# Layer norms whose inverse root comes from a logarithm, with the centring split between two engines and one clear of semaphores at the end

**Profiler page.** One profiled execution on the slowest core, in us unless ns is written; L12 is line 12 of the kernel. 1 busy time (PEld: TensorE's weight loads), 2 busy tenths in 40 slices (PEclk: granted clock), 3 DMA queues, 4 the chain that ended last, 5 costly groups with the idle time before them and its releaser, 6 DMA issues.

```text
span 746.0 us, 14148 instructions; the slowest of 8 cores (739.3 to 746.0 us)
## 1 busy us (share of the span) xinstructions
PE 689.5 (92%) x5341; PEld 665.3 (89%) x5341; DVE 503.7 (68%) x884; ACT 372.9 (50%) x718; POOL 297.9 (40%) x412
## 2 busy tenths in 40 slices
PE   3989999999999999979899999789599999999991
PEld 3989999999988999869899988788599999999991
DVE  3755756677667764656567776777789999857515
ACT  4346444444254354412365656544398878745312
POOL 0027322222013333112267766525769766640033
PEclk9999999999999999989799999899799999999996
DMA  8979896776749889529766865611356565337401
GB/s 236 264 219 184 241 247 211 203 226 212 210 126 302 233 274 277 175 67 234 249 196 172 257 142 203 209 31 53 148 173 191 175 192 176 113 114 265 132 2 58
DMA packets 74071, 137.88 MB, mean 185 GB/s; under 512 B 8780, under 2 KB 50284, under 8 KB 74004
## 3 DMA queue, kind: packets, MB, share of 16 engines
q1 hardware_dynamic: 64708, 103.16, 46.2%
q0 software_dynamic: 9296, 33.82, 16.0%
HBM read 112.98 MB, written 23.96 MB: 184 GB/s over the span
## 4 chain that ended last, share of the span: by engine, by line
PE 68%; POOL 9%; DVE 9%; issue 6%; DMA 4%; ACT 3%; SPq 1%; POOLq 0%; DVEq 0%; ACTq 0%
PE C_ps_all L146 10%; PE C_ps_all L148 9%; PE C_ps_all L147 9%; POOL B_p_lo L1725 7%; PE A_ps_t L520 4%; PE A_ps_a L146 4%; PE A_ps_a L148 4%; PE A_ps_a L147 4%; PE A_ps_b L146 4%; PE A_ps_b L147 3%; PE A_ps_b L148 3%; DMA A_x_raw<-x_prev 2%; PE A_ps_s L532 2%; PE A_ps_s L533 2%; DMA A_qu_raw<-w_qu 2%
## 5 line engine op out<-in xcount | busy, mean ns | idle before, releaser
L146 PE MATMUL C_ps_all<-C_x_hi,C_u_hi 128*128 128x266 f32 x352 | 101.8, 289 | 8.4 <-POOL C_x_lo L2240 8.4
L148 PE MATMUL C_ps_all<-C_x_hi,C_u_lo 128*128 128x266 f32 x352 | 101.5, 288 | 0.0
L147 PE MATMUL C_ps_all<-C_x_lo,C_u_hi 128*128 128x266 f32 x352 | 101.3, 288 | 0.0
L1422 PE MATMUL B_ps_l<-B_qa,B_ka 128*128 128x258 f32 (+2 forms) x256 | 74.6, 312 | 3.5 <-DMA B_qb<-B_mrow 2.2
L1725 POOL TENSOR_TENSOR B_p_lo<-B_p,B_p_hi 128x516 fp32r<-128x516 f32 x45 | 61.0, 1358 | 39.2 <-ACT B_p_hi L1538 39.2
L146 PE MATMUL A_ps_a<-A_x_hi,A_wk_hi 128*128 128x256 f32 (+1 forms) x256 | 74.6, 291 | 1.0 <-DVE A_kst L888 1.0
L146 PEld LDWEIGHTS C_ps_all<-C_x_hi,C_u_hi 128*128 128x128 f32 x352 | 67.5, 192 | 8.8 <-issue 8.8
L146 PE MATMUL A_ps_b<-A_wv_hi,A_x_hi 128*128 128x264 f32 (+1 forms) x240 | 70.0, 292 | 3.9 <-DVE A_wv_lo L855 2.0
L148 PE MATMUL A_ps_a<-A_x_hi,A_wk_lo 128*128 128x256 f32 (+1 forms) x256 | 72.8, 284 | 0.0
L147 PE MATMUL A_ps_a<-A_x_lo,A_wk_hi 128*128 128x256 f32 (+1 forms) x256 | 72.7, 284 | 0.0
L1213 POOL DMA_INDIRECT A_cache<-cache_k,A_idx x32 | 31.9, 997 | 101.6 <-PE A_ps_t L520 68.7
(11 more groups left out here) (311 smaller groups left out, 2284.6 us busy)
## 6 DMA issues: line engine op xcount, KB each, us to landing
C_u_raw<-w_up_t SPq DMA_DIRECT2D x44, 512.0 KB, 4.6
C_wd_raw<-w_down_t SPq DMA_DIRECT2D x16, 704.0 KB, 5.9
sc_v<-A_vst SPq DMA_DIRECT2D x12, 768.0 KB
sc_k<-A_kst SPq DMA_DIRECT2D x16, 512.0 KB, 4.2
A_x_raw<-x_prev SPq DMA_DIRECT2D x7, 1024.0 KB
B_va<-sc_v SPq DMA_DIRECT2D x8, 768.0 KB, 7.0
B_vl<-sc_v SPq DMA_DIRECT2D x8, 768.0 KB, 8.9
B_ka<-sc_k SPq DMA_DIRECT2D x16, 256.0 KB
```

The costliest lines, as they stand in the source:

```text
L146: nc.tensor.matmul(out, a_hi, b_hi, start=first, stop=False)
L147: nc.tensor.matmul(out, a_hi, b_lo, start=False, stop=False)
L148: return nc.tensor.matmul(out, a_lo, b_hi, start=False, stop=last)
L1422: nc.tensor.matmul(out, ka[b][:, keys], qa[:, h, cols], start=True, stop=False, skip_group_check=True)
```

**Timings so far.**

| what | value |
|---|---|
| time, median of 3 runs | 750.34 us (747.96 to 752.88) |
| the profiled execution's own time | 747.89 us |
| its span, slowest core | 746.0 us |
| spans of the 8 cores | 739.3 to 746.0 us |
| mean granted TensorE clock of the cores | 0.968 to 0.980 of full speed |
| TensorE matmul busy | 689.5 us (92%) |
| VectorE, ScalarE, GpSimd busy | 503.7, 372.9, 297.9 us |

**Computes.**

```python
def _layer_norm(x, g, b):
    xf = x.astype(jnp.float32)
    mu = jnp.mean(xf, axis=-1, keepdims=True)
    var = jnp.mean(jnp.square(xf - mu), axis=-1, keepdims=True)
    y = (xf - mu) * lax.rsqrt(var + LN_EPS) * g.astype(jnp.float32) + b.astype(jnp.float32)
    return y.astype(x.dtype)

# in _layer
    mix = jnp.einsum('btd,de->bte', jnp.concatenate([att, pool], axis=-1), w_out)   # w_out 1024x1024
    x1 = _layer_norm(ALPHA * x + mix, ln1_g, ln1_b)
    ff, new_conv = _conv_ffn(x1, conv_buf, w_up, b_up, w_conv, b_conv, w_down)      # 1024 -> 2x2816 -> 1024
    x2 = _layer_norm(ALPHA * x1 + ff, ln2_g, ln2_b)
```

**Patch.**

- The norm's inverse root: ScalarE takes a logarithm of the variance and then an exponential with a scale of -0.5, in place of the square root; VectorE's reciprocal is gone, and the Newton step stays. ScalarE, no longer VectorE, copies the mean out of PSUM. The table that holds both functions is loaded by an instruction of its own where the square root's was loaded, and the tables of the exponential (start of stage A) and of the GELU (third round of the up projection) are loaded by hand too.
- Centring: GpSimd subtracts the mean from chunks 0 to 5, VectorE from chunks 6 and 7 while ScalarE makes the inverse root.
- The first chunk of the first norm: VectorE writes its fine value to another buffer without waiting for ScalarE's high part, and takes its low part itself. TensorE starts with the products of the first chunk that need the high part alone.
- The sums over the width: TensorE takes chunk 6 ahead of what GpSimd has added.
- The semaphores of all stages are cleared by one call at the end, with one barrier; before there was one of each for every stage and one for what the stages share.

```diff
-    def __init__(self, nc, ctx, tag, at, end, banks=None):
-        self.nc, self.ctx, self.tag, self.at, self.end, self.sems = nc, banks or ctx, tag, at, end, []
-        ctx.callback(self.clear)
+    def __init__(self, nc, ctx, tag, at, end, home=None):
+        self.nc, self.ctx, self.tag, self.at, self.end = nc, ctx, tag, at, end
+        self.sems = home.sems if home else []
+        if home is None:
+            ctx.callback(self.clear)
...
-        m = Mem(nc, ctx, "A", keep["at"], keep["end"], banks)
+        m = Mem(nc, banks, "A", keep["at"], keep["end"], keep["mem"])
...
+            nc.scalar.preload_act_table_set("exp_and_others")
...
-    ADDED = 6
+    ADDED, BY_POOL = 6, 6
...
+        fine_0 = sq[:, 0, :]
...
             def gathered_sums(L):
 
                 pe.wait_ge(s["x_added"], was["x_added"] + (ADDED - 1) * (L + 1))
-                nc.tensor.matmul(ps[:, SUMS[L][1], 0:T], share[:, :], x_acc[:, :], start=True, stop=False)
+                nc.tensor.matmul(ps[:, SUMS[L][1], 0:T], share[:, :], x_acc[:, :], start=False, stop=False)
                 pe.wait_ge(s["sq_added"], was["sq_added"] + (ADDED - 1) * (L + 1))
-                nc.tensor.matmul(ps[:, SUMS[L][2], 0:T], share[:, :], sq_acc[:, :], start=True, stop=False)
+                nc.tensor.matmul(ps[:, SUMS[L][2], 0:T], share[:, :], sq_acc[:, :], start=False, stop=False)
 
             def sums(L, n):
                 pe.wait_ge(s["less_done"], was["less_done"] + DC * L + n + 1)
-                mean_sum = nc.tensor.matmul(ps[:, SUMS[L][1], 0:T], share[:, :], xr[:, n, :], start=False, stop=n == DC - 1)
+                mean_sum = nc.tensor.matmul(ps[:, SUMS[L][1], 0:T], share[:, :], xr[:, n, :], start=n == ADDED, stop=n == DC - 1)
                 if n == DC - 1:
                     mean_sum.then_inc(s["mean_done"], 1)
                 pe.wait_ge(s["sq_done"], was["sq_done"] + DC * L + n + 1)
-                last = nc.tensor.matmul(ps[:, SUMS[L][2], 0:T], share[:, :], sq[:, n % 4, :], start=False, stop=n == DC - 1)
+                last = nc.tensor.matmul(ps[:, SUMS[L][2], 0:T], share[:, :], sq[:, n % 4, :], start=n == ADDED, stop=n == DC - 1)
                 if n == DC - 1:
                     last.then_inc(s["moments"], 1)
 
                 if n == HEAD:
                     first_sum(L)
                 if n == DC - 1:
+                    sums(L, ADDED)
                     gathered_sums(L)
-                    for c in range(ADDED, DC):
-                        sums(L, c)
+                    sums(L, DC - 1)
...
             pe.wait_ge(s["u_lo_done"], was["u_lo_done"] + EARLY)
-            for c in range(DC):
-                pe.wait_ge(s["x_lo_done"], was["x_lo_done"] + c + 1)
+            pe.wait_ge(s["x_hi_done"], was["x_hi_done"] + 1)
+            for n in range(EARLY):
+                nc.tensor.matmul(ps[:, n % UR, 0:T], u_hi[:, n % UR, 0, :], x_hi[:, 0, :], start=True, stop=False)
+                nc.tensor.matmul(ps[:, n % UR, 0:T], u_lo[:, n % UR, 0, :], x_hi[:, 0, :], start=False, stop=False)
+            pe.wait_ge(s["x_lo_first"], was["x_lo_first"] + 1)
+            for n in range(EARLY):
+                nc.tensor.matmul(ps[:, n % UR, 0:T], u_hi[:, n % UR, 0, :], x_lo[:, 0, :], start=False, stop=False)
+            for c in range(1, DC):
+                pe.wait_ge(s["x_lo_done"], was["x_lo_done"] + c)
...
-            def load_root():
-
-                act.wait_ge(s["share_set"], was["share_set"] + 1)
-                nc.scalar.activation(warm[:, :], share[:, 0:1], ACT.Sqrt)
+            def load_log():
+                nc.scalar.preload_act_table_set("natural_log_exp_and_others")
 
             def take_root(L):
                 act.wait_ge(s["mean_done"], was["mean_done"] + L + 1)
                 nc.scalar.activation(t1[:, :], ps[:, SUMS[L][1], 0:T], ACT.Square).then_inc(s["mean_sq"], 1)
+                nc.scalar.activation(mean[:, :], ps[:, SUMS[L][1], 0:T], ACT.Copy).then_inc(s["mean_ready"], 1)
                 act.wait_ge(s["var_ready"], was["var_ready"] + L + 1)
-                nc.scalar.activation(root[:, :], var[:, :], ACT.Sqrt).then_inc(s["root_ready"], 1)
+                nc.scalar.activation(root[:, :], var[:, :], ACT.Ln).then_inc(s["log_ready"], 1)
+                act.wait_ge(s["log_ready"], was["log_ready"] + L + 1)
+                nc.scalar.activation(inv[:, :], root[:, :], ACT.Exp, scale=-0.5).then_inc(s["root_ready"], 1)
...
+                if n == 2:
+                    nc.scalar.preload_act_table_set("gelu_apprx_tanh_and_others")
...
+                rows = fine_0 if (L, n) == (1, 0) else xr[:, n, :]
+                nc.vector.scalar_tensor_tensor(xr[:, n, :], rows, ALPHA, ps[:, y_bank(DC * L + n), 0:T], ALU.mult, ALU.add)\
...
             def scale_rows(L):
 
                 dve.wait_ge(s["mean_sq"], was["mean_sq"] + L + 1)
-                nc.vector.tensor_copy(mean[:, :], ps[:, SUMS[L][1], 0:T]).then_inc(s["mean_ready"], 1)
                 dve.wait_ge(s["moments"], was["moments"] + L + 1)
                 nc.vector.scalar_tensor_tensor(var[:, :], ps[:, SUMS[L][2], 0:T], EPS, t1[:, :], ALU.add, ALU.subtract).then_inc(s["var_ready"], 1)
+                dve.wait_ge(s["mean_ready"], was["mean_ready"] + L + 1)
+                for c in range(BY_POOL, DC):
+                    nc.vector.tensor_tensor(xr[:, c, :], xr[:, c, :], mean[:, :], ALU.subtract).then_inc(s["late_centred"], 1)
                 dve.wait_ge(s["root_ready"], was["root_ready"] + L + 1)
-                link(nc.vector.reciprocal(inv[:, :], root[:, :]))
                 link(nc.vector.tensor_tensor(t1[:, :], inv[:, :], var[:, :], ALU.mult))
                 link(nc.vector.scalar_tensor_tensor(t1[:, :], t1[:, :], -0.5, inv[:, :], ALU.mult, ALU.mult))
                 link(nc.vector.scalar_tensor_tensor(inv[:, :], t1[:, :], 1.5, inv[:, :], ALU.add, ALU.mult))
 
             def scaled(L, c):
-                dve.wait_ge(s["centred"], was["centred"] + DC * L + c + 1)
+                if c < BY_POOL:
+                    dve.wait_ge(s["centred"], was["centred"] + BY_POOL * L + c + 1)
+                else:
+                    dve.wait_ge(s["late_centred"], was["late_centred"] + (DC - BY_POOL) * L + c - BY_POOL + 1)
                 nc.vector.tensor_tensor(xr[:, c, :], xr[:, c, :], inv[:, :], ALU.mult).then_inc(s["scaled"], 1)
 
             def fine(c):
 
+                if c == 0:
+                    dve.wait_ge(s["scaled"], was["scaled"] + 1)
+                    nc.vector.tensor_scalar(fine_0, xr[:, 0, :], norm[:, 0, 0:1], norm[:, 1, 0:1], ALU.mult, ALU.add).then_inc(s["x_fine"], 1)
+                    return
                 dve.wait_ge(s["x_hi_done"], was["x_hi_done"] + c + 1)
                 nc.vector.tensor_scalar(xr[:, c, :], xr[:, c, :], norm[:, 0, c:c + 1], norm[:, 1, c:c + 1], ALU.mult, ALU.add)\
                     .then_inc(s["x_fine"], 1)
...
             scale_rows(0)
             scaled(0, 0)
-            for c in range(DC):
+            fine(0)
+            scaled(0, 1)
+            dve.wait_ge(s["x_fine"], was["x_fine"] + 1)
+            dve.wait_ge(s["x_hi_done"], was["x_hi_done"] + 1)
+            nc.vector.tensor_tensor(x_lo[:, 0, :], fine_0, x_hi[:, 0, :].bitcast(F32), ALU.subtract).then_inc(s["x_lo_first"], 1)
+            for c in range(1, DC):
...
             def centre(L):
                 pool.wait_ge(s["mean_ready"], was["mean_ready"] + L + 1)
-                for c in range(DC):
+                for c in range(BY_POOL):
                     nc.gpsimd.tensor_tensor(xr[:, c, :], xr[:, c, :], mean[:, :], ALU.subtract).then_inc(s["centred"], 1)
...
             centre(0)
-            for c in range(DC):
+            for c in range(1, DC):
                 pool.wait_ge(s["x_fine"], was["x_fine"] + c + 1)
                 nc.gpsimd.tensor_tensor(x_lo[:, c, :], xr[:, c, :], x_hi[:, c, :].bitcast(F32), ALU.subtract).then_inc(s["x_lo_done"], 1)
```

More of the change, by code:

```diff
@@ L148, in three_passes, with stage_project @@
     return nc.tensor.matmul(out, a_lo, b_hi, start=False, stop=last)
-def stage_project(nc, io, sc, keep, ctx):
+def stage_project(nc, io, sc, keep):
     RQ, FIRST_PIECES = 7, 2
@@ L331, in stage_project @@
         spent += [(s[n], TAUS // 2) for n in ("folded", "folds_in", "cv_hi_done", "cv_lo_done", "qk_done", "st_half", "st_done")]
+        spent += [(s["tops_done"], TAUS // 8), (s["parts_done"], CHUNKS // 2)]
         spent += [(s[n], TAUS) for n in ("t_done", "kt_hi_done", "kt_lo_done")]
@@ L1216, in stage_project, with stage_attention @@
         return Stage(sync, tensor, scalar, vector, gpsimd)
-def stage_attention(nc, io, sc, keep, ctx):
+def stage_attention(nc, io, sc, keep):
     PAIRS = TILES // 2
@@ L1260, in stage_attention @@
     with ExitStack() as banks:
-        m = Mem(nc, ctx, "B", keep["at"], keep["mix_at"], banks)
+        m = Mem(nc, banks, "B", keep["at"], keep["mix_at"], keep["mem"])
```

(22 more changed lines are left out.)

**Forecast.** TensorE bounds most of the kernel, but the change acts where a serial ScalarE, VectorE and GpSimd chain sets the time. Terms 1.3 + 3.0 + 1.5 = 5.8 us take 750.3 to 744.5 us, range 740.5 to 748.5.

**Effect.** The change made the kernel a little faster: the median went from 750.13 to 745.9 us. On 750.13 us that is 4.6 us (3.3 to 5.9). The prediction had said 744.5 us.

The account below looks back on a forecast made before the run.

Parts of the forecast that it names:

- The step on the norm's chain: Either norm: reciprocal (1.83 us) and mean copy (0.43) leave, one ScalarE operation (0.43) enters; 1.8 us, less up to 0.7.
- the 1.3 forecast: Second norm, up to the output: the shorter serial chain saves 1.3 us.
- The step on the first norm: First norm: TensorE starts some 3.5 us earlier, waits about 1 us, chunk 6's order gives 0.4; 3.0 us counted.
- second wait: First norm, after the first chunk's nine products: TensorE waits about 1 us for the second chunk's low part.
- What the prediction said of the clock: After the first norm: granted clock averaged 0.75 from 530 to 540; its slow part moves earlier with TensorE's start, without vanishing.
- The step at the end: After the last vector operation, 5.7 us nearly idle: three of four clears and barriers go; 1.5 us, the least certain term.
- The feared slowdown: Hand table loads in both chains, split centring delaying VectorE beyond the reciprocal, no end gain: about 752 us; over 1% slower 0.03.

Follow-up runs that it names:

- a second kernel: Changed kernel with four closing clears of semaphores, a barrier each, and chunk 6 summed after what GpSimd added, both put back; 746.79 us.

**Why the prediction held, and which of its terms did not.**

The change replaced the norms' square root and reciprocal by a logarithm and an exponential, shared the centring between GpSimd and VectorE, let VectorE make the first chunk's low part, moved one sum and merged the closing clears of semaphores into one. It was forecast to take 5.8 us off 750.3 (1.3 in the second norm, 3.0 in the first, 1.5 at the end), to 744.5 us; the kernel took 745.9 us, at a ratio of 0.9939 (0.9922 to 0.9956). In the traces the stretches gave 1.03 us in the second norm, 3.03 in the first and 0.70 at the end. The total is near the forecast in part by luck, as the steps below show.

**The main cause of the gain.** TensorE resumes earlier after the first norm, and without running dry again. Counted from the start of ScalarE's square of the mean, its first up product came after 6.79 us instead of 8.81, and the first up block was ready to be copied after 17.20 us instead of 19.39. Together with the sum that was moved ahead (0.84 us) this is 3.03 of the 4.81 us by which the changed stretches of the trace became shorter. The second norm gave 1.03 us, the merged clears 0.70.

**Which parts carry it.** With the first chunk's low part put back on GpSimd and TensorE waiting for it, TensorE started 1.40 us later; the copy came 1.41 us later in the mean, but 0.8 us later on four cores and 2.0 on the other four, so that this price is a rough one. With all eight centrings on GpSimd, TensorE started 0.99 us earlier but then ran dry for 0.6 us; the copy came 1.52 us later and the second norm ended 0.47 us later. With the square root and the reciprocal put back, the copy came 0.40 us later and the second norm ended 0.55 us later. The three losses at the copy overlap, as they add up to 3.3 us where the whole difference is 2.19. The logarithm, first in the change's name, is thus a small part of the gain.

**The step on the norm's chain: one loss foreseen, one left out.** The prediction counted 1.8 us for the reciprocal and the copy of the mean, and took off up to 0.7 because VectorE's two centrings might end after the exponential. The inverse root is ready only 0.48 us sooner. The exponential ends 1.63 us sooner than the reciprocal did (3.51 us after the start of the square of the mean before, 1.88 now), not 1.8, as the copy of the mean had held up the square root by 0.24 us and not by its 0.43 (the square root started 1.23 us after the square of the mean, the logarithm starts after 0.99). Of these 1.63 us 0.61 go to the wait for the two centrings, as foreseen, and 0.54 to the Newton step, which takes 2.68 us instead of 2.14. That second loss was not in the sum. The missing reciprocal alone does not make it: with all eight centrings on GpSimd, and the reciprocal gone as well, the Newton step took 2.14 us as before the change. It came with the two centrings on VectorE, behind which every one of the three operations took longer than alone: 0.77 to 0.97 us while GpSimd was centring, and 0.44 us when GpSimd's centring was cut to one column, where the inverse root was ready after 3.29 us. With the square root and the reciprocal put back behind the two centrings the Newton step took 1.73 us, since GpSimd had got on with its centring during the reciprocal. So the 1.80 us of the reciprocal were worth 0.90 at the inverse root. The Trainium skill's page "SBUF — State Buffer", section "Who interferes with whom", says that a VectorE operation with two SBUF inputs and a GpSimd operation that reads SBUF exclude each other, and that the one that comes second waits for the other to finish; the 0.77 to 0.97 us beside GpSimd against 0.44 us without it agree with that. At the end of the second norm 1.03 us arrive of the 1.3 forecast, because GpSimd also ends sooner and the scalings behind it run more freely: eight take 3.19 us instead of 3.74.

**The step on the first norm: the sum right, the way there not.** The prediction let TensorE start 3.5 us earlier, then made it wait about 1 us for the second chunk's low part, added 0.4 us for the moved sum, and arrived at 3.0 us (its terms make 2.9). In the trace the moved sum gave 0.84 us and the start 2.02 us, 1.40 of them by the first low part. Beside that part the 3.5 us would have needed about 2.1 us from the norm's chain, and 0.62 came. And there was no second wait: the nine products of the first chunk ran at half clock, 2.1 us in all, and the low part was complete only 0.06 us before the product that reads it began. These errors cancelled in the sum, and that is luck, since the wait was no small term. With a wait of 0.9 us put into just this place, the copy came after 19.38 us, as late as before the change: the granted clock stayed at 0.50 until at least 14.2 us after the start of the square of the mean, instead of 11.7 at most in the changed kernel (13.0 in a second kernel without the wait). Such a wait took the whole gain of the 2.02 us, and not 1 us of it. What the prediction said of the clock held: the slow part moved with the start and did not vanish, as 0.50 lasted 4.1 to 5.4 us from TensorE's start before and 3.6 to 4.9 us after.

**The step at the end: oversized.** Of the nearly idle 5.7 us after VectorE's last operation, 1.5 us were put down to three of four clears and their barriers. The trace of the kernel before shows three clears and not four, of 0.24, 0.61 and 0.09 us, and the one clear that is left takes 0.87 us, nearly as long as the three. So two barriers went and hardly any clearing: from the landing of the last store to the end it was 2.67 us on every core before and 1.90 after, 0.77 us less, and 2.67 again when the clears were kept apart. The larger part of the stretch is the store, which landed 2.70 to 3.18 us after VectorE's last operation before and 2.85 to 3.18 us after.

**The feared slowdown did not come.** Had the table loads by hand fallen into the chains, each would have added its 1.28 us. In the trace the load ahead of the first norm stands at 514.65 us, between two operations of ScalarE and ended 6 us ahead of the square of the mean, and the second norm's inverse root is ready exactly as long after its own square of the mean (5.20 us) as the first norm's. Both kernels make four such loads. The Trainium skill's page "ScalarE: Activation LUTs", section "What ACT_TABLE_LOAD costs", states 1283 ns for such a load and about 1380 ns of drain with it. The trace agrees with the first, 1.28 us, and shows no such drain: ScalarE's neighbouring operations end 0.02 us before the load and start 0.01 us behind it.

**What to carry to other kernels.**

When an operation is taken out of a chain, look at what another engine was doing beside it: if the operations that move up compete with that engine, part of the gain is given back, and here 1.63 us became 0.48 in the norm's chain. Where TensorE resumes after an idle stretch, an early start pays only if the work behind it is fed without a gap; price a possible gap by the clock that it keeps low and not by its own length. Before calls are merged, look at which of their work stays: here the clearing stayed (0.94 and 0.87 us) and two barriers went. Put back one part at a time before a gain is credited to the part that gave the change its name.

**What the runs showed of the hardware.**

- A wait of 0.9 us, shortly after TensorE had resumed from 6.4 us of idleness, made the first block behind it ready 2.18 us later. The granted clock stayed at 0.50 (1.2 GHz) to between 14.2 and 15.0 us after the start of the square of the mean, on all eight cores, against 10.4 to 11.7 us without the wait (10.1 to 13.0 us in a second kernel with the same start and no wait). A wait of 0.6 us, with a start 1.0 us earlier, had a similar end (0.50 until 13.8 to 15.0 us).
- The moment when the clock returns can part the cores of one run in two groups. With TensorE starting 8.19 us after the square of the mean on every core, and without a wait behind it, four cores had the clock back at 11.2 to 11.6 us and four at 13.8 to 14.4 us, and their first blocks came 1.2 us apart (17.92 to 18.11 us, 19.10 to 19.36 us). What parts them is not shown.
- GpSimd's six centrings beside VectorE's two-operand operations cost the inverse root 1.91 us (5.20 us, against 3.29 us with one column) and the second norm's end 2.26 us (9.09 against 6.83 us): more than any part of the change gained there.
- Clearing semaphores in one call instead of three saved hardly any clearing time (0.87 us against 0.24, 0.61 and 0.09 us); with two barriers fewer the whole saved 0.77 us on every core.
